# The forget heads' mask moved from TensorE products into VectorE's maximum, and the running softplus sum multiplied as two halves

**Profiler page.** How to read it: one execution, slowest core, us unless ns; L and a number is a source line. 1 busy time by engine, 2 the same in 40 slices (tenths; PEclk the granted TensorE clock), 3 DMA queues, 4 the chain that set the end, 5 groups by cost and what they waited for, 6 DMA issues and landing times.

```text
span 1782.1 us, 34460 instructions
## 1 busy us (share of the span) xinstructions
PE 1762.3 (99%) x13740; PEld 1708.8 (96%) x13740; DVE 1401.5 (79%) x1980; ACT 942.9 (53%) x1556; POOL 64.1 (4%) x168
## 2 busy tenths in 40 slices
PE   8999999999999999999999999999999999999998
PEld 8999999999988899999999999999999988899997
DVE  6857998779977757946998789469987688499975
ACT  5433655565567744533655545336555445266555
POOL 0000000002122201000000000000000000000000
PEclk9999999999999999999999999999999999999999
DMA  5243333336565422333343333333432323244332
GB/s 158 81 129 85 106 108 95 98 88 192 177 173 133 119 60 78 101 96 95 96 118 95 93 98 95 100 90 100 115 95 84 95 69 106 74 119 119 95 93 74
DMA packets 335156, 187.06 MB, mean 105 GB/s; under 512 B 18976, under 2 KB 325728, under 8 KB 335008
## 3 DMA queue, kind: packets, MB, share of 16 engines
q1 hardware_dynamic: 331568, 175.63, 35.3%
q0 software_dynamic: 2608, 8.72, 1.3%
q10 hardware_dynamic: 832, 0.62, 0.1%
HBM read 171.51 MB, written 10.82 MB: 102 GB/s over the span
## 4 chain that ended last, share of the span: by engine, by line
PE 86%; DVE 9%; issue 2%; ACT 2%; DMA 1%; DVEq 0%; ACTq 0%; POOL 0%; SPq 0%; POOLq 0%
PE pair L2574 47%; PE pair L2546 17%; PE pair L2515 8%; PE pair L2908 4%; PE pair L848 1%; PE pair L2561 1%; PE pair L832 1%; DVE w_lo L1992 1%; PE pair L2750 1%; PE pair L768 1%; PE pair L789 1%; DVE w_lo L2008 1%; PE pair L2837 1%; PE pair L811 1%; PE pair L797 1%
## 5 line engine op out<-in xcount | busy, mean ns | idle before, releaser
L2574 PE MATMUL pair<-b_hi,w_hi 128*128 128x264 f32 (+1 forms) x1464 | 416.7, 285 | 2.0 <-DVE b_lo L2143 1.6
L2574 PE MATMUL pair<-b_hi,w_lo 128*128 128x264 f32 (+1 forms) x1464 | 414.7, 283 | 0.0
L2574 PE MATMUL pair<-b_lo,w_hi 128*128 128x264 f32 (+1 forms) x1464 | 414.6, 283 | 0.0
L2574 PEld LDWEIGHTS pair<-b_hi,w_hi 128*128 128x128 f32 x1464 | 275.8, 188 | 4.2 <-issue 2.9
L2574 PEld LDWEIGHTS pair<-b_lo,w_hi 128*128 128x128 f32 x1464 | 276.0, 189 | 0.0
L2574 PEld LDWEIGHTS pair<-b_hi,w_lo 128*128 128x128 f32 x1464 | 275.5, 188 | 0.0
L1510 ACT ACTIVATE w_hi<-sums_w 128x1024 fp32r<-128x1024 f32 x188 | 198.6, 1056 | 103.8 <-PE pair L2574 60.7
L1510 ACT ACTIVATE w_hi<-raw_all 128x1024 fp32r<-128x1024 f32 (+1 forms) x188 | 158.9, 845 | 141.4 <-PE pair L2574 100.5
L2574 PE MATMUL pair<-blocks_hi,w_hi 128*128 128x264 f32 (+1 forms) x816 | 231.7, 284 | 0.8 <-ACT parts L1693 0.8
L2574 PE MATMUL pair<-blocks_hi,w_lo 128*128 128x264 f32 (+1 forms) x816 | 231.3, 283 | 0.0
L2574 PE MATMUL pair<-blocks_lo,w_hi 128*128 128x264 f32 (+1 forms) x816 | 231.2, 283 | 0.0
(11 more groups left out here) (346 smaller groups left out, 3825.2 us busy)
## 6 DMA issues: line engine op xcount, KB each, us to landing
raw_all<-in_w_ffn_in SPq DMA_DIRECT2D x173, 512.0 KB, 4.0
raw_all<-in_w_ffn_out SPq DMA_DIRECT2D x64, 512.0 KB, 4.3
raw_all<-in_w_ffn_out SPq DMA_DIRECT2D x32, 384.0 KB, 3.5
raw_all<-in_w_attn_in SPq DMA_DIRECT2D x24, 512.0 KB, 4.5
qk_dram<-qk_hi POOLq DMA_DIRECT2D x16, 264.0 KB, 4.4
qk_dram<-qk_lo POOLq DMA_DIRECT2D x16, 264.0 KB, 2.9
raw_all<-in_w_attn_out SPq DMA_DIRECT2D x8, 512.0 KB, 5.4
head_v<-v_tok SPq DMA_DIRECT2D x16, 160.0 KB, 2.6
```

Source lines behind the costliest of these rows:

```text
L2574: mm = nc.tensor.matmul(dst, w[slot][:, c0 + kk * P:c0 + (kk + 1) * P], rhs(v, kk), start=(fresh and kk == 0 and w is w_hi and v == 0), st ...
```

**Old kernel.**

- median of 3 runs: 1783.48 us (1783.11 to 1789.88)
- the profiled execution: 1784.02 us, span 1782.1 us
- TensorE busy: 1762.3 us, 99% of the span
- VectorE busy: 1401.5 us, 79%
- ScalarE busy: 942.9 us, 53%
- chain that ended last: PE 86%, DVE 9%, issue 2%, ACT 2%

**Reference program.**

```python
z = einsum(qa, ka) * scale                         # A: stick-breaking
log_not = where(strict, log_sigmoid(-z), 0.0)
rest = cumsum(log_not, axis=3, reverse=True) - log_not
a_w = where(strict, exp(log_sigmoid(z) + rest), 0.0)
out_sb = einsum(a_w, va)

s = einsum(qb, kb) * scale + c[..., q, None] - c[..., None, k]   # B: forgetting
p = softmax(where(causal, s, -inf), axis=-1)
out_fox = einsum(p, vb)
```

**Change tried.**

1. The mask of B leaves TensorE. `ident_r`, `causal_r` and their products go. VectorE's maximum over the scores becomes `tensor_tensor_reduce`: it reads the scores in PSUM and `late_mask` in SBUF, writes -(scores + mask) back into PSUM, and takes the minimum of what it writes. ScalarE's exp then has scale -1. `late_mask` (0 except for the last 128 columns) is made once by GpSimd ahead of the stores of q and k. The wait for the scores becomes an instruction of its own (`wait_apart`).
2. With s = 3 the scores lie 112 columns into `pair2`, so that the bank border falls at column 400 of them: 400 and 128 columns in place of 512 and 16.
3. The running sum is multiplied in float32r, as a high part (`stick_hi`, made by ScalarE after `act_probs` and ahead of `act_split`) and a low part (`stick_lo`, made by VectorE after `fox_turned` and ahead of the low part of the softplus). With s = 0 the two softplus parts that exist already are used.

```diff
@@ -183,6 +183,10 @@
         w_hi = [sb(f"w_hi{i}", [P, UNIT], F32R) for i in range(RING)]
         w_lo = [sb(f"w_lo{i}", [P, UNIT], F32R) for i in range(RING)]
         norm = ExitStack()
+        stick_hi = sb("stick_hi", [P, T], F32R, norm)
+        stick_lo = sb("stick_lo", [P, T], F32R, norm)
+        norm.close()
+        norm = ExitStack()
         rinv = sb("rinv", [P, T], F32, norm)
         sumsq = sb("sumsq", [P, T], F32, norm)
         sq = sb("sq", [P, T], F32, norm)
...
@@ -199,8 +203,7 @@
         neg_ones = sb("neg_ones", [P, P])
         causal = sb("causal", [P, P])
         tri_r = sb("tri_r", [P, P], F32R)
-        ident_r = sb("ident_r", [P, P], F32R)
-        causal_r = sb("causal_r", [P, P], F32R)
+        neg_ones_r = sb("neg_ones_r", [P, P], F32R)
         eps_col = sb("eps_col", [P, 1])
         root_col = sb("root_col", [P, 8])
         rinv_col = sb("rinv_col", [P, 8])
@@ -270,6 +273,7 @@
         qk_hi = [sb(f"qk_hi{i}", [P, T], F32R, late) for i in range(2)]
         qk_lo = [sb(f"qk_lo{i}", [P, T], F32R, late) for i in range(2)]
         c_room = sb("c_room", [P, 4 * T], F32R, late)
+        late_mask = sb("late_mask", [P, T], F32, late)
         first_probs = sb("first_probs", [P, META], F32, late)
         first_turned = sb("first_turned", [P, META], F32, late)
         c_parts = c_room[0:NH, :].rearrange("p (k t) -> p k t", k=4)
...
@@ -457,9 +463,15 @@
 
             return probs[s][:, META + (s + 1) * P:(s + 2) * P]
 
+        def p_psum(g):
+
+            return psum[1][:, 0, :] if g % 2 == 0 else psum[2][:, :, :].rearrange("p a b -> p (a b)")
+
         def s_psum(g):
 
-            return psum[1][:, 0, :] if g % 2 == 0 else psum[2][:, :, :].rearrange("p a b -> p (a b)")
+            return p_psum(g)[:, 512 - OWN:] if g % 4 == 3 else p_psum(g)
+
+        OWN = META + 3 * P
 
         FIRST_S = 384
         FIRST_T = 2 * P
@@ -762,21 +774,15 @@
                 q0, nk = fox_tile(g)
                 count_ge(pe, pt_out, c - 1)
                 sc = s_psum(g)
-                for c0, c1 in ((0, min(nk, 512)), (512, nk)):
+                for c0, c1 in ((0, min(nk, OWN)), (OWN, nk)):
                     if c1 > c0:
                         for q, k in ((fx_qq[e], fx_kk[e]), (fx_qc[e], fx_kc[e])):
                             mm = nc.tensor.matmul(sc[:, c0:c1], q[:, q0:q0 + P], k[:, c0:c1],
                                                   start=q is fx_qq[e], stop=True, skip_group_check=True)
-                for c0, c1 in ((q0, min(q0 + P, 512)), (512, q0 + P)):
-                    if c1 > c0:
-                        mm = nc.tensor.matmul(sc[:, c0:c1], ident_r[:, :], causal_r[:, c0 - q0:c1 - q0],
-                                              start=False, stop=True, skip_group_check=True)
                 if s == 0:
                     for q, k in ((fx_qq[e], fx_kk[e]), (fx_qc[e], fx_kc[e])):
-                        nc.tensor.matmul(sc[:, FIRST_S:FIRST_S + META], q[:, 0:P], k[:, 0:META],
-                                         start=q is fx_qq[e], stop=True, skip_group_check=True)
-                    mm = nc.tensor.matmul(sc[:, FIRST_S:FIRST_S + META], ident_r[:, :], causal_r[:, 0:META],
-                                          start=False, stop=True, skip_group_check=True)
+                        mm = nc.tensor.matmul(sc[:, FIRST_S:FIRST_S + META], q[:, 0:P], k[:, 0:META],
+                                              start=q is fx_qq[e], stop=True, skip_group_check=True)
                 mm.then_inc(s_done, 1)
 
             def sticks(hp, g):
@@ -789,13 +795,15 @@
                     nc.tensor.matmul(z[:, 0:stick_cols(g)], tri_r[:, :], part[:, 0:stick_cols(g)],
                                      start=False, stop=True, skip_group_check=True)
                 if s > 0:
-                    pe.wait_ge(stick_ready, c + 1)
-                if s == 0:
-                    later, c0 = softplus[g % 2][:, nq:nq + META], P
-                else:
-                    later, c0 = stick[:, k0 + P:T], k0 + P - q0
-                nc.tensor.matmul(z[:, c0:nq], neg_ones[:, :], later, start=False, stop=True,
-                                 skip_group_check=True).then_inc(sticks_done, 1)
+                    pe.wait_ge(stick_low, 6 * hp + 3 * e + s)
+                for v in range(2):
+                    if s == 0:
+                        later, c0 = (sp_hi, sp_lo)[v][g % 2][:, nq:nq + META], P
+                    else:
+                        later, c0 = (stick_hi, stick_lo)[v][:, k0 + P:T], k0 + P - q0
+                    mm = nc.tensor.matmul(z[:, c0:nq], neg_ones_r[:, :], later, start=False, stop=True,
+                                          skip_group_check=True)
+                mm.then_inc(sticks_done, 1)
 
             def turn(hp, g):
                 e, s, c = g // 4, g % 4, STEPS * hp + g
@@ -805,7 +813,7 @@
                 if s == 0:
 
                     pe.wait_ge(first_exp, 2 * hp + e + 1)
-                sc = s_psum(g)
+                sc = p_psum(g)
                 for b in range(s + 2):
                     cols = slice(b * P, (b + 1) * P)
                     mm = nc.tensor.transpose(sc[:, cols], probs[s][:, cols], ident[:, :])
...
@@ -923,10 +930,9 @@
                 product(n1 + m, m % RING, DK, X, False)
 
         def attn_act(act, ph, split, tail, root, a_high, s23_high, s14_high, a22_high, p1_copy, u2_copy, u4_copy, X, A):
-            act.wait_ge(consts2, 3)
+            act.wait_ge(consts2, 2)
             nc.scalar.activation(tri_r[:, :], neg_tri[:, :], ACT.Copy).then_inc(tri_ready, 1)
-            nc.scalar.activation(ident_r[:, :], ident[:, :], ACT.Copy).then_inc(tri_ready, 1)
-            nc.scalar.activation(causal_r[:, :], causal[:, :], ACT.Copy).then_inc(tri_ready, 1)
+            nc.scalar.activation(neg_ones_r[:, :], neg_ones[:, :], ACT.Copy).then_inc(tri_ready, 1)
             act.wait_ge(fg_landed, 32)
             nc.scalar.activation(wf_hi[:, :, :], wf_raw[:, :, :], ACT.Copy).then_inc(wf_split, 1)
             act.wait_ge(drained, ph.n0)
@@ -979,16 +985,24 @@
                 if s == 0:
                     act.wait_ge(first_max, 2 * hp + g // 4 + 1)
                 count_ge(act, p_turned, c - 1)
-                nc.scalar.activation(probs[s][:, 0:nk], s_psum(g)[:, 0:nk], ACT.Exp, bias=stats[:, g % 2, 0:1],
-                                     accum_out=stats[:, g % 2, 1:2]).then_inc(p_exp, 1)
+                nc.scalar.activation(probs[s][:, 0:nk], s_psum(g)[:, 0:nk], ACT.Exp, scale=-1.0,
+                                     bias=stats[:, g % 2, 0:1], accum_out=stats[:, g % 2, 1:2]).then_inc(p_exp, 1)
                 if s == 0:
                     nc.scalar.activation(first_probs[0:META, :], s_psum(g)[0:META, FIRST_S:FIRST_S + META], ACT.Exp,
-                                         bias=stats[0:META, 2, 0:1], accum_out=stats[0:META, 2, 1:2]).then_inc(first_exp, 1)
+                                         scale=-1.0, bias=stats[0:META, 2, 0:1],
+                                         accum_out=stats[0:META, 2, 1:2]).then_inc(first_exp, 1)
 
             def act_split(hp, g):
                 c, w = STEPS * hp + g, stick_cols(g)
                 act.wait_ge(sp_masked, c + 1)
                 nc.scalar.activation(sp_hi[g % 2][:, 0:w], softplus[g % 2][:, 0:w], ACT.Copy).then_inc(sp_high, 1)
+
+            def stick_high(hp, g):
+                if g % 4 == 0:
+                    return
+                later = slice(stick_tile(g)[0] + P, T)
+                act.wait_ge(stick_ready, STEPS * hp + g + 1)
+                nc.scalar.activation(stick_hi[:, later], stick[:, later], ACT.Copy).then_inc(stick_hi_ready, 1)
 
             p, nxt = ph.pairs[0], ph.pairs[1]
             plain_qk_high(0)
@@ -1064,6 +1078,7 @@
                 act_probs(hp, g)
                 if first and g < 3:
                     v_turned_out(act, 5 if g == 1 else 9, copy)
+                stick_high(hp, g)
                 act_split(hp, g)
                 if first and g == 1:
                     v_turned_out(act, 7, copy)
@@ -1250,10 +1265,16 @@
                 e, s, c = g // 4, g % 4, STEPS * hp + g
                 q0, nk = fox_tile(g)
                 sc = s_psum(g)
-                dve.wait_ge(s_done, c + 1)
-                nc.vector.tensor_reduce(stats[:, g % 2, 0:1], sc[:, 0:nk], AXX, ALU.max, negate=True).then_inc(max_done, 1)
+                wait_apart(dve, s_done, c + 1)
+                if first_of_all(hp, g):
+                    dve.wait_ge(mask_ready, 2)
+                own = sc[:, 0:nk]
+                nc.vector.tensor_tensor_reduce(own, own, late_mask[:, T - nk:T], -1.0, -MASKED, ALU.add, ALU.min,
+                                               stats[:, g % 2, 0:1]).then_inc(max_done, 1)
                 if s == 0:
-                    nc.vector.tensor_reduce(stats[0:META, 2, 0:1], sc[0:META, FIRST_S:FIRST_S + META], AXX, ALU.max, negate=True).then_inc(first_max, 1)
+                    own = sc[0:META, FIRST_S:FIRST_S + META]
```

(14 more changed lines are left out.)

13 lines of the change are left out of this document (7 added, 6 removed).

**Predicted.** TensorE was taken to bound the kernel, with ScalarE and VectorE nearly critical at s = 3. Savings of 10.0 us were offset by waits: loop pairs -0.2, first pair +0.2, sum 0.0, so 1783.5 us; range 1776 to 1789.

**Effect.** The changed kernel takes 1786.74 us (median of 12 runs, 1784.94 to 1791.05), the kernel before 1783.14 beside it (12 runs, 1782.53 to 1789.88). The profiled execution of the changed kernel has 1785.76 us and a span of 1783.8 (before 1784.02 and 1782.1). The ratio is estimated from all runs and is not the quotient of the two medians.

A forecast was written before the change was run, and what follows sets the result against it.

The forecast's parts named there:

- TensorE's savings: Per head: masks 0.55, running sum 0.56, scores at s = 3 0.14; 1.25 us, 10.0 for eight heads.
- VectorE and ScalarE's rows: Added per head: stick_lo 1.1 us, stick_hi 1.05; fused maximum priced as the reduction, its result's read 0.09 each.
- Rival two: Fused maximum on VectorE streams at half rate: 0.85 us per head, 6.8 in all, 1790.3 us; chance 0.16.
- s = 3, +0.40: Second head, from sticks of s = 2 to softplus products of s = 3: stick_hi's 0.45 less slack, +0.40 us.
- s = 2, +0.30: Second head: the low softplus comes later and TensorE earlier, 1.1 us against a cover of 0.76; +0.30 new waiting.
- The heads: Net per loop pair: first head +0.28, second head -0.34, together -0.06 us; three pairs -0.2.
- rival one: Waits of +0.40, +0.30 and +0.36 are halved, so 2.9 us of savings arrive: 1780.6 us; chance 0.18.
- the cover: How early the softplus low part is ready before TensorE takes it: 0.76 us at s = 2, 602.18 to 602.33 at s = 3.
- Rival three: One-pass products paced by weight loading; if sticks saved nothing, 0.3 at s = 3 per head goes, 1785.9 us; chance 0.06.
- The clock: TensorE's granted clock, 1.00 throughout the pass, expected unchanged; added waits under 0.5 us each beside 0.5 to 0.7.
- +0.2 us from a chain: First pair: added VectorE and ScalarE work +1.2 and +0.35, against TensorE's savings of 1.3; net +0.2 us.
- the signs named: Loop pass near 31 us, qk_lo wait 0.4 to 0.8 at s = 3, stick_hi without gap, VectorE about 27.5 busy.

The follow-up runs named there:

- experiment 12: Changed kernel with a plain maximum reduction in place of the fused one, mask left out: 1790.81 us, ratio 1.0023.
- experiment 5: Changed kernel without stick_hi and stick_lo, the softplus parts multiplied in their place, so the running sum is missing from the result: 1779.49 us, ratio 0.9978.
- experiment 7: Changed kernel with softplus parts made ahead of the halves, and the running sum in plain float32 at s = 3 only: 1787.01 us, ratio 1.0014.
- experiment 6: Changed kernel with softplus parts made ahead of the halves, and a plain float32 running sum in the first pair, steps 1 to 6: 1781.64 us, ratio 0.999.
- experiment 1: Masks and cut scores of the change alone, the running sum left in plain float32 without halves: 1782.01 us, ratio 0.9983.
- experiment 8: Changed kernel with unread products ahead of the products at each s = 3, plus three around step 2's scores in the first pair: 1783.10 us, ratio 0.9993.
- 3: Changed kernel with one unread 256-column product per head ahead of the products at s = 3: 1787.82 us, ratio 1.0007.
- experiment 9: experiment 6 plus three unread 256-column products in step 2 of the first pair: 1783.15 us, ratio 0.9992.
- experiment 11: Kernel before the change plus three unread 256-column products early in the first pair, a control: 1784.55 us, ratio 0.9996.
- experiment 10: Changed kernel with softplus parts made ahead of the halves, plus three unread products early in the first pair: 1784.11 us, ratio 0.9995.
- 4: Changed kernel with the softplus parts made ahead of stick_hi on ScalarE and stick_lo on VectorE: 1782.25 us, ratio 0.9987.

**Why the prediction was right, and which step of it failed.**

The forecast of 1783.5 us missed 1786.74 by 3.2 us; no change within 0.5%, and the range, held. They held with the help of luck: at full clock the change was 1.7 us better than forecast, and the clock took 3.4 us, in the profiled execution, that the forecast did not have. Either error is small beside the 8.9 us of 0.5%. The main idea held: what TensorE saves is nearly all given back in waits at s = 3, behind the two engines that feed it. Its terms:

- **TensorE's savings**: 1.25 us per head. The prices hold: the one-pass products took 0.36 for 400 columns (605.52 above) against 0.37 taken, scores at s = 3 0.64 against 0.69 before, where 0.55 was expected: 0.09 less saved.
- **VectorE and ScalarE's rows**: the next instruction started 0.35 us after `stick_lo` of 272 columns (599.76 to 600.11) and 0.52 after that of 400 (603.53 to 604.05), where 0.36 and 0.49 were counted; `stick_hi` of 400 columns gave way after 0.44 (602.96 to 603.40), where 0.45 was. The fused maximum streams at the reduction's speed (experiment 12). Its read of the result lasts 0.14, but at 601.76 the next instruction started with it; experiment 12 dropped it without effect. The 0.09 taken was too dear.
- **Rival two** had the rule from the Trainium skill, "Vector Engine (DVE) Microarchitecture Reference", section "Points that are easy to get wrong", on its side only by its reason. The trace disagrees with that reading: 709 ns at 528 columns against 703 for the reduction, so a result accumulated with one operand in PSUM did not halve the rate.
- **s = 3, +0.40**: in the second head the stretch grew by 0.57 (2.61 to 3.18). ScalarE's 0.44 for `stick_hi` was as forecast; 0.24 more came since ScalarE had to wait for the running sum in VectorE's row, which the forecast had named only under rival two; and 0.10 of the slack was used where 0.05 was counted. Taking the halves away (experiment 5) leaves 2.86 (595.25 + 0.29 = 595.54 to 598.40), so 0.32 is the halves' own, in the order of the change, and 0.25 comes without them.
- **s = 2, +0.30**: did not come. TensorE waits for no low part at s = 2 in the loop; the four waits for `qk_lo` from 545 to 607 are those of s = 3.
- **The heads**: first +0.02 (forecast +0.28), second -0.50 (forecast -0.34), a loop pair -0.48 (forecast -0.06). The second head adds up: +0.57 in the stretch and 1.07 saved outside it, where 1.04 was forecast. In the first head, where the split of the last output also lies in VectorE's row, the same stretch grew by 0.88 (583.72 to 587.34 before, 585.84 to 590.34 after), and the rest of the head saved about as much. Over the profiled executions the change is worth -1.7 us at full clock where the forecast had 0.0, of which 0.4 stands ahead of the heads and so is none of it. So the sum went in the direction of rival one, about half as far as its 2.9 us, though not evenly: the cover was thick at s = 2 and thin at s = 3.
- **Rival three** falls: the products are shorter, and experiment 7 shows the largest to be worth 0.29 us per head net.
- **The clock**: this is the step that failed most. "I expect no change in it" rested on the clock of the loop pass in the earlier trace rows and on waits under 0.5 us each. In the loop pass read there it did hold. It fell in the first pair, where TensorE was now idle 1.5 us instead of 0.28 ahead of 541, and in the pass behind it, 3.4 us in the profiled execution; and half of all runs had a lower clock still, as many runs had in the other kernels whose idle stretch at 514 to 520 the halves had lengthened from 1.5 us. The first pair stood in the forecast with +0.2 us from a chain (at full clock it was +0.6); what was not asked is how much idle time TensorE already had there.

Of the signs named, a pass under 30 or over 31.7 did not come (30.43); TensorE waits 0.60 us for `qk_lo` at s = 3, inside the 0.4 to 0.8; VectorE is busy 26.2 us in the window, not 27.5; and `stick_hi` follows ScalarE's read with a gap of 0.13 us (602.83 to 602.96), where none was expected.

The best version that computes everything is experiment 6 by its median (1781.64, ratio 0.999, 0.9981 to 0.9998) and experiment 1 by its ratio (0.9983, 0.9971 to 0.9994). They were not run beside each other, and their intervals overlap. The masks are the part that gains: at full clock 3.4 us alone (1778.7 against 1782.1), and with the halves added 1.7 of it is lost again (1780.4).

**What to carry to other kernels.**

When a change makes TensorE's work shorter and gives the two engines that feed it more, look up where TensorE is already idle, in every stage that the change touches and not only in the steady loop, and count the added waits there together: here the falls of the clock cost twice what the change gained at full clock. Ask of each part of a change what it brings alone: here the masks gain 3.4 us at full clock and the halves on top of them lose 1.7. Put the operand that is waited for first ahead of the one that is waited for second; the order of two instructions was worth 0.4 us per pass. The changed kernel's runs spread from 1784.9 us at a mean clock of 0.997 to 1791.1 at 0.993; such a kernel should be compared at equal clock before its median is explained.

**What the runs showed of the hardware.**

- Falls of the clock came in two sizes: 3.4 us long, costing 1.7 us, and 10 to 14 us long, costing 5 to 7. During them TensorE's busy share went up to 4.00 of 4 us, so a busy TensorE is no sign of a full clock.
- Added products that nobody reads in the first pair took a kernel's low runs from 9 of 12 to 0 of 11 and its median down by 4.7 us (experiment 8 against 3). At full clock the early ones cost 0.6 us (experiment 9 against 6), 1.0 (experiment 11 against the kernel before) and 2.0 (experiment 10 against 4).
- VectorE's fused mask and maximum with one operand in PSUM and its result written back there took 0.71 us at 528 columns, and replacing it by a plain reduction changed a pass by 0.01 us.
- The read of its accumulator is 0.14 us long, and in both heads of a loop pass, at s = 3, the next instruction started together with it (601.76 in the second).
